# Two reordered queues around the last attention head: spatial-gating groups spread over VectorE's queue, one weight cast moved ahead on ScalarE's

## The chip, the cores and the metric

The kernel runs on one core of a Trainium2 chip, as one program with one queue per engine: TensorE (PE), VectorE (DVE), ScalarE (ACT), GpSimd (POOL) and SyncE (SP), which issues most of the DMAs. Semaphores are the only links between the queues. The metric is the device time of one execution in microseconds; less is better.

## What is computed

Two transformer-like blocks on a sequence of 512 tokens of width 1024, in float32. The first holds a pooling layer and a latent-attention layer. The second, in which the change lies, is:

```python
h = rms_norm(x, mix_norm_g) @ w_in            # -> q, k, v, forget gates, z
attn = forgetting_attention(q, k, v, log_f)   # 8 heads of width 64
sgu  = zu * (w_s(masked) @ layer_norm(zv) + b_s)   # 8 groups of width 64; zu, zv = split(gelu(z))
merged = concat([rms_norm(attn, g[:512]), rms_norm(sgu, g[512:])])
x = x + merged @ w_out
x = x + (silu(gate) * up) @ w_down            # feed-forward on rms_norm(x)
return rms_norm(x, final_norm_g)
```

## The kernel before

Every large product runs as three matmuls on split operands (a high and a low float32r part each; lines 2101 to 2103, the helper `three`). A weight tile of 128x1024 comes by DMA into one of two `raw` buffers. ScalarE casts it to its high part (`split_tile`, line 768), GpSimd subtracts to get the low part (line 700), and both lie in a ring of four slots. The cast of a tile waits until the tile four places before it has been used up (the semaphore `tile_used`, which TensorE raises behind the last matmul of a tile).

The order of work on each engine is written out by hand. The eight attention heads run in a loop over `h`. Behind the scores of a head, TensorE transposes the probabilities, ScalarE writes their high parts (line 991) and VectorE their low parts (`transposed_low`, line 1663), and `weigh_fox` multiplies by the values into bank 5, which VectorE copies to `attn` (line 1846). A "pair" is two heads, so pair 3 is complete after the last head.

The last head (h = 7) also carries the spatial gating. `sgu_mix` on TensorE makes the eight mixed groups. `gate_groups` on VectorE adds the bias and multiplies by `zu` (line 1801), one instruction for a group, reading a bank and `zu`. `sgu_mix((6, 7))` reuses a bank and so waits for the first two groups.

Behind the last head two square means are needed. That of the attention comes from `attn_square` on ScalarE (line 1113), `square_sum` on VectorE (line 1863, three sums in a row, the last of which raises `attn_summed`), and `mean` on TensorE (line 2125), whose result goes through a reciprocal (line 1875) and a square root (line 1166) to `attn_inv`. That of the gating branch comes from four "branch squares" on ScalarE (line 1158), a small reciprocal, a square root and four scalings of `zu` (line 1163).

TensorE multiplies the attention by the output weights in eight products m = 0 to 7 (`attn_product`). Tile n of the mix_out weights serves products 2n and 2n + 1 in their attention half. Products 0 to 3 wait with their last pair until behind the mean; products 4 to 6 follow; then come the first `branch_transposes`, which wait until VectorE has freed banks 6 and 7 by adding products 0 and 1 to x (lines 1891 and 1892, `attn_added` at 2). Product 7 and the rest of the transposes follow, and then the products of the gating half.

The weight tiles of these products are numbers 20 to 27 of the stage. `split_mix(24)` casts tile 24 into the slot of tile 20, which serves products 0 and 1:

```python
            def split_mix(i):

                split_tile("mix", 0, i - AHEAD)
...
                if not starts(turn, t, RING):
                    act.wait_ge(tile_used, turn * RING + (t - RING + 1))
...
                if pairs[-1] == AC - 1:
                    last.then_inc(tile_used if m % 2 else half_tile, 1)
```

Of the kernel before, what the change touches and what calls it, by code (L numbers as in the profile page):

```python
# [44 lines left out]
SGU_G, SGU_D = 8, 64  # L45
# [224 lines left out]
def build(nc, x_in, stream, columns, counts_in, positions, rows_in, w_s, stream_wide, spill, xg_spill, out):  # L270
    f32, f32r, i32 = mybir.dt.float32, mybir.dt.float32r, mybir.dt.int32
    ACT = mybir.ActivationFunctionType
    ALU = mybir.AluOpType
    X = mybir.AxisListType.X
    ctx = ExitStack()
    with ctx:
        def sem(name):
            return ctx.enter_context(nc.semaphore(name))
# [4 lines left out]
        def place(kib, name, shape, dtype=f32):  # L283

            with ExitStack() as s:
                if kib:
                    s.enter_context(nc.sbuf_tensor(f"below_{name}", [P, int(kib * 256)], f32))
                return s.enter_context(nc.sbuf_tensor(name, shape, dtype))

        def plain(ap):  # L290
            return ap.bitcast(f32)
# [90 lines left out]
        attn_sq, attn_sqsum = place(64, "attn_sq", [P, FOX_PAIRS, S]), place(72, "attn_sqsum", [P, S])  # L382
# [21 lines left out]
        def col(name, k=0):  # L404
            at = COLUMNS[name] + k
            return cols[:, at:at + 1]
# [56 lines left out]
        attn_squared, attn_summed, attn_mean, attn_prepared, attn_inv_done = (sem(n) for n in ("attn_squared", "attn_summed", "attn_mean", "attn_prepared", "attn_inv_done"))  # L463
# [286 lines left out]
        def _(act):  # L750
# [8 lines left out]
            def split_tile(stage, turn, j):  # L759

                t = TILE[stage] + j + AHEAD
                if isinstance(turn, int) and t >= N_TILES:
                    return
                act.wait_ge(tile_loaded[t % RAW], turn * (16 * RING // RAW) + 16 * (t // RAW + 1))
                if not starts(turn, t, RING):
                    act.wait_ge(tile_used, turn * RING + (t - RING + 1))
                width = WIDE if isinstance(turn, int) and t in WIDE_TILES else D
                act.activation(w_hi[:, t % RING, 0:width], raw[:, t % RAW, 0:width], ACT.Copy).then_inc(tile_hi, 1)  # L768
# [283 lines left out]
            def split_mix(i):  # L1052

                split_tile("mix", 0, i - AHEAD)
# [53 lines left out]
            def attn_high(pair):  # L1108
                act.wait_ge(fox.out, 2 * pair + 2)
                act.activation(attn_hi[:, pair, :], attn[:, pair, :], ACT.Copy, scale=col("out_norm", pair)).then_inc(attn_hi_done, 1)  # L1110

            def attn_square(pair):
                act.activation(attn_sq[:, pair, :], attn[:, pair, :], ACT.Square).then_inc(attn_squared, 1)
# [37 lines left out]
                attn_square(pair)  # L1151
            attn_high(FOX_PAIRS - 1)
            attn_square(FOX_PAIRS - 1)
            act.wait_ge(sgu_gated, SGU_G)
            for b in range(NB):
                if b:
# [4 lines left out]
            act.wait_ge(branch_inv_done, 1)  # L1161
            for b in range(NB):
                act.activation(zu[:, b, :], zu[:, b, :], ACT.Copy, scale=branch_inv[:, b:b + 1]).then_inc(branch_scaled, 1)
            split_mix(24)
            act.wait_ge(attn_prepared, 1)
            act.activation(attn_inv[:], attn_inv[:], ACT.Sqrt).then_inc(attn_inv_done, 1)
            split_mix(25)
# [139 lines left out]
        def _(dve):  # L1307
            own = [0]

            def settle(instruction):  # L1310

                own[0] += 1
                instruction.then_inc(steps, 1)
                dve.wait_ge(steps, own[0])
# [417 lines left out]
            def qk_evacuate(m):  # L1732
                dve.wait_ge(tile_used, MIXED["qk"[m % 2], m // 2] + 1)
                if m >= 2:
                    dve.wait_ge(qk_lo, m - 1)
                dve.scalar_tensor_tensor(qk_t[m % 2][:], bank[QK_BANK[m]][:], 1.0 if m % 2 else FOX_D ** -0.5, inv[:],
                                         ALU.mult, ALU.mult).then_inc(qk_ready, 1)

            def qk_low(m):
                hi, lo = ((fq_hi, fq_lo), (fk_hi, fk_lo))[m % 2]  # L1740
                dve.wait_ge(qk_hi, m + 1)
                dve.tensor_tensor(lo[:, m // 2, :], qk_t[m % 2][:], plain(hi[:, m // 2, :]), ALU.subtract).then_inc(qk_lo, 1)
# [46 lines left out]
            def attn_low(pair):  # L1789
                dve.wait_ge(attn_hi_done, pair + 1)  # L1790
                dve.scalar_tensor_tensor(attn_lo[:, pair, :], attn[:, pair, :], col("out_norm", pair), plain(attn_hi[:, pair, :]),
                                         ALU.mult, ALU.subtract).then_inc(attn_lo_done, 1)

            def gate_groups(groups):

                dve.wait_ge(z_gelu, 2)
                for g in groups:
                    dve.wait_ge(sgu_mixed, g // 2 * 2 + 2)
                    mine = zu[:, :, SGU_D * g:SGU_D * (g + 1)]
                    at = NB * SGU_D * (g % 2)  # L1800
                    dve.scalar_tensor_tensor(mine, bank[SGU_BANK[g // 2]][:, at:at + NB * SGU_D].rearrange("p (b d) -> p b d", b=NB),
                                             col("b_s", g), mine, ALU.add, ALU.mult).then_inc(sgu_gated, 1)

            qk_evacuate(2)
            peaks(fox, 0, 1.0, (0, 1, 2))
            normalise(fox, 0, f_prob, HEADS)
            qk_evacuate(3)
            for h in range(FOX_HEADS):
                transposed_low(fox, h, f_prob_t_hi, f_prob_t_lo, (0, 1))
                if h == 0:  # L1810
                    qk_low(2)
                    qk_low(3)
                if h in (1, 3):
                    qk_evacuate(h + 4)
                if h + 1 < FOX_HEADS:
                    peaks(fox, h + 1, 1.0, (0,))
                else:
                    gate_groups(range(4))
                transposed_low(fox, h, f_prob_t_hi, f_prob_t_lo, (2, 3))
                if h + 1 < FOX_HEADS:  # L1820
                    peaks(fox, h + 1, 1.0, (1, 2))
                    if h == 4:
                        dve.wait_ge(ln_in, 32)
                        for b in range(NB):
                            dve.scalar_tensor_tensor(zv[:, b, :], zv[:, b, :], moments[:, b, 0:1], ln_g[:],
                                                     ALU.subtract, ALU.mult).then_inc(ln_centred, 1)
                    if h == 6:
                        attn_low(2)
                    normalise(fox, h + 1, f_prob, HEADS)
                    if h == 5:  # L1830
                        dve.wait_ge(ln_rstd, 1)
                        dve.wait_ge(ln_centred, NB)
                        for b in range(NB):
                            dve.scalar_tensor_tensor(zv[:, b, :], zv[:, b, :], rstd[:, b:b + 1], ln_b[:],
                                                     ALU.mult, ALU.add).then_inc(zvn_ready, 1)
                else:
                    gate_groups(range(4, SGU_G))
                if h in (1, 3):
                    qk_low(h + 4)
                if h in (0, 2):  # L1840
                    qk_evacuate(h + 4)
                if h in (2, 4):
                    attn_low(h // 2 - 1)
                dve.wait_ge(fox.weighted, h + 1)
                rows = slice(FOX_D * (h % 2), FOX_D * (h % 2 + 1))
                dve.tensor_copy(attn[rows, h // 2, :], bank[5][rows, :]).then_inc(fox.out, 1)
                if h in (0, 2):
                    qk_low(h + 4)
                if h == 3:

                    dve.wait_ge(z_gelu, 1)
                    for b in range(NB):
                        t = dve.bn_stats(stats[:, b, :], zv[:, b, :])
                    settle(t)
                    for b in range(NB):
                        t = dve.bn_aggr(moments[:, b, :], stats[:, b:b + 1, :])
                    settle(t)
                    settle(dve.tensor_scalar(rstd[:], moments[:, :, 1], EPS, None, ALU.add))
                    dve.reciprocal(rstd[:], rstd[:]).then_inc(ln_prepared, 1)
            def square_sum(pair):  # L1860

                dve.wait_ge(attn_squared, pair + 1)
                return dve.tensor_tensor(attn_sqsum[:], attn_sq[:, 0, :] if pair == 1 else attn_sqsum[:], attn_sq[:, pair, :], ALU.add)

            settle(square_sum(1))
            settle(square_sum(2))
            attn_low(FOX_PAIRS - 1)
            square_sum(3).then_inc(attn_summed, 1)
            dve.wait_ge(attn_mean, 1)
            settle(dve.tensor_scalar(attn_inv[:], bank[5][:], 1.0 / D_ATTN, EPS, ALU.mult, ALU.add))  # L1870

# [935 lines left out]
```

## Time and profile before

| | |
|---|---|
| median of 3 runs | 1300.34 us (1299.59 to 1300.74) |
| the profiled execution | 1299.91 us, its span 1298.2 us |
| mean granted TensorE clock | 0.999 |
| TensorE busy | 1289.8 us, 99% of the span |
| VectorE, ScalarE, GpSimd busy | 67%, 46%, 36% |
| last head, its gating and the first transposes | about 889 to 914 us |

The span runs from the first to the last instruction on the core. The execution's own time is 1.7 us more than its span. All times of instructions below are microseconds from the span's start.

### The profile page before, as it was taken

Reading aid. Unit: us, or ns where it says so; the run is one execution under the profiler, and the core shown is the slowest. Engines: PE = TensorE matmul, PEld = TensorE weight load, DVE = VectorE, ACT = ScalarE, POOL = GpSimd, SP = SyncE. Lnnn points to the kernel's source line nnn. Section 1 sums busy time; section 2 is a strip of 40 time slices with the busy share of each in tenths; the row PEclk is TensorE's granted clock in tenths of the full one; section 3 lists DMA queues with packets and bytes.
Section 4 is the critical chain, followed back from the end, with each engine's and each line's share of the span. In section 5 each row is a group of like instructions: output and inputs, shape, how many; then the busy total and the mean of one; then the engine's idle time right before and its main releaser. Section 6 shows DMA issues by size and latency. Waiting matters only on the chain.

```text
span 1298.2 us, 17978 instructions
## 1 busy us (share of the span) xinstructions
PE 1289.8 (99%) x6934; PEld 1095.9 (84%) x6934; DVE 871.9 (67%) x1239; ACT 596.8 (46%) x989; POOL 461.3 (36%) x208
## 2 busy tenths in 40 slices
PE   9999999999999999999999999999999999999998
PEld 7888888898778888888888788898879999998886
DVE  7999726889292366665534574567989999985442
ACT  5223323435343465666733345568464444443223
POOL 2444544445444442443544343323430000015441
PEclk9999999999999999999999999999999999999999
DMA  4333423224722522325143345543323323323331
GB/s 164 98 98 106 123 88 97 77 85 139 274 84 89 145 55 77 82 68 210 49 162 98 115 147 147 132 114 114 98 66 130 98 99 118 111 83 113 114 96 67
DMA packets 47874, 143.64 MB, mean 111 GB/s; under 512 B 6032, under 2 KB 6032, under 8 KB 47024
## 3 DMA queue, kind: packets, MB, share of 16 engines
q1 hardware_dynamic: 43984, 129.88, 32.7%
q10 hardware_dynamic: 3808, 12.64, 2.8%
q8 instruction: 55, 0.90, 0.3%
q14 instruction: 27, 0.22, 0.1%
HBM read 121.46 MB, written 10.49 MB: 102 GB/s over the span
## 4 chain that ended last, share of the span: by engine, by line
PE 76%; issue 12%; POOL 6%; DVE 4%; ACT 2%; DMA 1%; POOLq 0%; SPq 0%; ACTq 0%
PE bank L2101 24%; PE bank L2103 23%; PE bank L2102 23%; POOL w_lo L700 6%; PE bank L2339 2%; PE bank L2328 1%; PE bank L2329 1%; DVE out_w L1400 0%; PE bank L2125 0%; DMA x<-x_in 0%; DVE out_t L1362 0%; DMA raw<-stream 0%; PE bank L2484 0%; PE bank L2485 0%; DVE y_lo L1366 0%
## 5 line engine op out<-in xcount | busy, mean ns | idle before, releaser
L700 POOL TENSOR_TENSOR w_lo<-raw,w_hi 128x1024 fp32r<-128x1024 f32 (+1 forms) x146 | 367.0, 2519 | 532.0 <-ACT w_hi L768 532.0
L768 ACT ACTIVATE w_hi<-raw 128x1024 fp32r<-128x1024 f32 x149 | 156.1, 1054 | 199.4 <-PE bank L2103 129.0
L745 POOL TENSOR_TENSOR w_lo<-raw,w_hi 128x1024 fp32r<-128x1024 f32 x22 | 53.6, 2439 | 263.0 <-DVE w_lo L1958 204.5
L2101 PE MATMUL bank<-pool_xg,w_hi 128*128 128x512 f32 x248 | 98.5, 397 | 0.2 <-POOL w_lo L700 0.2
L2102 PE MATMUL bank<-pool_xg,w_hi 128*128 128x512 f32 x248 | 98.1, 396 | 0.0
L2103 PE MATMUL bank<-pool_xg,w_lo 128*128 128x512 f32 x248 | 98.1, 395 | 0.0
L2101 PE MATMUL bank<-right,w_hi 128*128 128x256 f32 x336 | 94.4, 281 | 0.0
L2102 PE MATMUL bank<-right,w_hi 128*128 128x256 f32 x336 | 94.1, 280 | 0.0
L2103 PE MATMUL bank<-right,w_lo 128*128 128x256 f32 x336 | 94.1, 280 | 0.0
L2101 PE MATMUL bank<-y_hi,w_hi 128*128 128x512 f32 (+1 forms) x232 | 89.2, 385 | 0.0
L2102 PE MATMUL bank<-y_lo,w_hi 128*128 128x512 f32 (+1 forms) x232 | 89.0, 384 | 0.0
L2103 PE MATMUL bank<-y_hi,w_lo 128*128 128x512 f32 (+1 forms) x232 | 89.0, 383 | 0.0
L2040 DVE TENSOR_TENSOR act<-acts,act 128x512 fp32r<-128x512 f32 x22 | 47.6, 2166 | 51.1 <-ACT act L1226 51.1
L2101 PE MATMUL bank<-w_hi,act 128*128 128x512 f32 x176 | 70.1, 398 | 0.0
L2103 PE MATMUL bank<-w_hi,act 128*128 128x512 f32 x176 | 69.9, 397 | 0.0
L2102 PE MATMUL bank<-w_lo,act 128*128 128x512 f32 x176 | 69.5, 395 | 0.0
L2101 PEld LDWEIGHTS bank<-right,w_hi 128*128 128x128 f32 x336 | 63.2, 188 | 0.1
L2103 PEld LDWEIGHTS bank<-right,w_lo 128*128 128x128 f32 x336 | 63.3, 188 | 0.0
L2102 PEld LDWEIGHTS bank<-right,w_hi 128*128 128x128 f32 x336 | 63.2, 188 | 0.0
L2101 PE MATMUL bank<-mla_xg,w_hi 128*128 128x512 f32 x152 | 60.9, 400 | 0.0
L2102 PE MATMUL bank<-mla_xg,w_hi 128*128 128x512 f32 x152 | 60.1, 396 | 0.0
L2103 PE MATMUL bank<-mla_xg,w_lo 128*128 128x512 f32 x152 | 60.1, 395 | 0.0
(451 smaller groups left out, 3628.2 us busy)
## 6 DMA issues: line engine op xcount, KB each, us to landing
raw<-stream SPq DMA_DIRECT2D x187, 512.0 KB, 3.7
raw_x<-stream SPq DMA_DIRECT2D x18, 512.0 KB, 4.8
spill<-x ACTq DMA_DIRECT2D x2, 2048.0 KB, 8.1
xg_spill<-mla_xg ACTq DMA_DIRECT2D x2, 2048.0 KB, 12.0
rope_q<-turned_hl SPq DMA_DIRECT2D x64, 64.0 KB, 2.6
zx<-xg_spill SPq DMA_DIRECT2D x2, 1536.0 KB, 9.8
stacked<-fq SPq DMA_DIRECT2D x24, 128.0 KB
stacked<-fk SPq DMA_DIRECT2D x24, 128.0 KB
```

The source lines that it names most:

```text
L700: pool.tensor_tensor(w_lo[:, j % RING, 0:width], raw[:, j % RAW, 0:width], plain(w_hi[:, j % RING, 0:width]), ALU.subtract).then_inc(tile_ ...
L745: pool.tensor_tensor(w_lo[:, s, 0:D], raw[:, d % RAW, 0:D], plain(w_hi[:, s, 0:D]), ALU.subtract).then_inc(tile_lo, 1)
L768: act.activation(w_hi[:, t % RING, 0:width], raw[:, t % RAW, 0:width], ACT.Copy).then_inc(tile_hi, 1)
L2040: dve.tensor_tensor(act_lo[:, d % ACT_RING, :], acts[:, d, :], plain(act_hi[:, d % ACT_RING, :]), ALU.subtract).then_inc(act_lo_done, 1)
L2101: pe.matmul(target, a_hi, b_hi, start=start, stop=False)
L2102: pe.matmul(target, a_hi, b_lo, start=False, stop=False)
L2103: return pe.matmul(target, a_lo, b_hi, start=False, stop=stop)
L2328: pe.matmul(target, rope_q[:, g % 2, j, a], rope_k_hi[:, 0:n], start=False, stop=False)
L2329: last = pe.matmul(target, rope_q[:, g % 2, j, a], rope_k_lo[:, 0:n], start=False, stop=True)
L2339: last = pe.transpose(bank[3 + b % 2][:, P * (q - b):P * (q - b + 1)], source[:, ROW[q] + P * b:ROW[q] + P * (b + 1)], ident[:])
```

## The change

On VectorE the eight gate groups of the last head, before in two portions of four, come in four portions of two: ahead of the low parts (2, 3), behind them, behind the second square sum, and behind the third. The first square sum moves ahead of the copy of the last head. On ScalarE `split_mix(24)` moves from behind the four scalings of `zu` to a place ahead of the four branch squares. Nothing is added or taken away.

```diff
@@ ScalarE
             attn_high(FOX_PAIRS - 1)
             attn_square(FOX_PAIRS - 1)
+            split_mix(24)
             act.wait_ge(sgu_gated, SGU_G)
             for b in range(NB):
                 if b:
@@
             for b in range(NB):
                 act.activation(zu[:, b, :], zu[:, b, :], ACT.Copy, scale=branch_inv[:, b:b + 1]).then_inc(branch_scaled, 1)
-            split_mix(24)
             act.wait_ge(attn_prepared, 1)
@@ VectorE
+            def square_sum(pair):
+
+                dve.wait_ge(attn_squared, pair + 1)
+                return dve.tensor_tensor(attn_sqsum[:], attn_sq[:, 0, :] if pair == 1 else attn_sqsum[:], attn_sq[:, pair, :], ALU.add)
+
@@
                 else:
-                    gate_groups(range(4))
+                    gate_groups(range(2))
                 transposed_low(fox, h, f_prob_t_hi, f_prob_t_lo, (2, 3))
@@
                 else:
-                    gate_groups(range(4, SGU_G))
+                    gate_groups(range(2, 4))
+                    settle(square_sum(1))
@@
-            settle(square_sum(1))
             settle(square_sum(2))
+            gate_groups(range(4, 6))
             attn_low(FOX_PAIRS - 1)
             square_sum(3).then_inc(attn_summed, 1)
+            gate_groups(range(6, SGU_G))
             dve.wait_ge(attn_mean, 1)
```

ScalarE's queue behind the last head, before the change. `attn_sq` are the squares of the attention, `w_hi` is a weight cast, `junk,branch_sq` the branch squares:

```order
L1110 ACTIVATE attn<-attn,cols 128x512 [waits fox_head_out]
L1113 ACTIVATE attn_sq<-attn 128x512
L1158 ACTIVATE junk,branch_sq<-zu 128x512 [waits sgu_gated]
L1158 ACTIVATE junk,branch_sq<-zu 128x512 [waits branch_squared] x3
L1160 ACT_TABLE_LOAD
L1160 ACTIVATE branch_inv<-branch_inv 128x4 [waits branch_prepared]
L1163 ACTIVATE zu<-zu,branch_inv 128x512 [waits branch_inv_done]
L1163 ACTIVATE zu<-zu,branch_inv 128x512 x3
L768 ACTIVATE w_hi<-raw 128x1024 [waits tile_used,tile_loaded_0]
L1166 ACTIVATE attn_inv<-attn_inv 128x512 [waits attn_prepared]
```

The same place of ScalarE's queue in the changed kernel:

```order
L1110 ACTIVATE attn<-attn,cols 128x512 [waits fox_head_out]
L1113 ACTIVATE attn_sq<-attn 128x512
L768 ACTIVATE w_hi<-raw 128x1024 [waits tile_used,tile_loaded_0]
L1159 ACTIVATE junk,branch_sq<-zu 128x512 [waits sgu_gated]
L1159 ACTIVATE junk,branch_sq<-zu 128x512 [waits branch_squared] x3
L1161 ACT_TABLE_LOAD
L1161 ACTIVATE branch_inv<-branch_inv 128x4 [waits branch_prepared]
L1164 ACTIVATE zu<-zu,branch_inv 128x512 [waits branch_inv_done]
L1164 ACTIVATE zu<-zu,branch_inv 128x512 x3
L1166 ACTIVATE attn_inv<-attn_inv 128x512 [waits attn_prepared]
```

The cast with its wait on `tile_used` now stands ahead of the branch squares and of both square roots.

VectorE's queue from the second half of the last head's low parts to the mean, before the change. `zu` rows are gate groups, `attn_sqsum` rows the three sums, the COPY is that of the last head:

```order
L1801 SCALAR_TENSOR_TENSOR zu<-bank,cols,zu 128x4x64 [waits sgu_mixed] x3
L1663 TENSOR_TENSOR f_prob_t<-bank,f_prob_t 128x256 [waits fox_head_prob_t_hi]
L1663 TENSOR_TENSOR f_prob_t<-bank,f_prob_t 128x128 [waits fox_head_prob_t_hi]
L1801 SCALAR_TENSOR_TENSOR zu<-bank,cols,zu 128x4x64 [waits sgu_mixed,z_gelu]
L1801 SCALAR_TENSOR_TENSOR zu<-bank,cols,zu 128x4x64 [waits sgu_mixed] x3
L1846 COPY attn<-bank 64x512 [waits fox_head_weighted]
L1863 TENSOR_TENSOR attn_sqsum<-attn_sq 128x512 [waits attn_squared]
L1863 TENSOR_TENSOR attn_sqsum<-attn_sqsum,attn_sq 128x512 [waits attn_squared,dve_steps]
L1791 SCALAR_TENSOR_TENSOR attn<-attn,cols 128x512 [waits attn_hi_done,dve_steps]
L1863 TENSOR_TENSOR attn_sqsum<-attn_sqsum,attn_sq 128x512 [waits attn_squared]
L1870 TENSOR_SCALAR attn_inv<-bank 128x512 [waits attn_mean]
```

The same place in the changed kernel, from behind the low parts on:

```order
L1801 SCALAR_TENSOR_TENSOR zu<-bank,cols,zu 128x4x64 [waits sgu_mixed,z_gelu]
L1801 SCALAR_TENSOR_TENSOR zu<-bank,cols,zu 128x4x64 [waits sgu_mixed]
L1807 TENSOR_TENSOR attn_sqsum<-attn_sq 128x512 [waits attn_squared]
L1852 COPY attn<-bank 64x512 [waits fox_head_weighted,dve_steps]
L1807 TENSOR_TENSOR attn_sqsum<-attn_sqsum,attn_sq 128x512 [waits attn_squared]
L1801 SCALAR_TENSOR_TENSOR zu<-bank,cols,zu 128x4x64 [waits sgu_mixed,z_gelu,dve_steps]
L1801 SCALAR_TENSOR_TENSOR zu<-bank,cols,zu 128x4x64 [waits sgu_mixed]
L1791 SCALAR_TENSOR_TENSOR attn<-attn,cols 128x512 [waits attn_hi_done]
L1807 TENSOR_TENSOR attn_sqsum<-attn_sqsum,attn_sq 128x512 [waits attn_squared]
L1801 SCALAR_TENSOR_TENSOR zu<-bank,cols,zu 128x4x64 [waits sgu_mixed,z_gelu]
L1801 SCALAR_TENSOR_TENSOR zu<-bank,cols,zu 128x4x64 [waits sgu_mixed]
L1872 TENSOR_SCALAR attn_inv<-bank 128x512 [waits attn_mean]
```

The first sum stands ahead of the copy, and groups 4 and 5 stand between the second sum and the low part of pair 3. On TensorE, GpSimd and SyncE no instruction moves.

## Rows read from the trace of the kernel before

**Rows 1.** The page, busy time of each engine over the span.

```profile
PE 1289.8 (99%) x6934; PEld 1095.9 (84%) x6934; DVE 871.9 (67%) x1239; ACT 596.8 (46%) x989; POOL 461.3 (36%) x208
```

**Rows 2.** Who PE waited for, over the span: total us, times, longest.

```profile
PE bank L2215 <- DVE ones L1475: 1.1, 1, 1.1
...
PE bank L2125 <- DVE attn_sqsum L1863: 0.3, 1, 0.3
```

**Rows 3.** Timeline, PE: start, duration, line, tiles, count, idle before.

```profile
896.00 0.38 PE L2101 MATMUL bank<-f_prob_t,fv 128*128 128x256 f32 x1
...
900.75 0.40 PE L2103 MATMUL bank<-attn,w_lo 128*128 128x512 f32 x1
901.42 1.10 PE L2125 MATMUL bank<-attn_sqsum,ones 128*128 128x512 f32 x2 [0.27 <-DVE attn_sqsum L1863]
...
903.51 0.39 PE L2103 MATMUL bank<-attn,w_lo 128*128 128x512 f32 x1
...
913.32 0.40 PE L2103 MATMUL bank<-attn,w_lo 128*128 128x512 f32 x1
913.65 1.06 PE L2568 MATMUL bank<-ident,zu 128*128 128x128 f32 x8
```

**Rows 4.** Timeline, ACT, from the attention squares to the second cast.

```profile
895.25 1.66 ACT L1113 ACTIVATE attn_sq<-attn 128x512 f32<-128x512 f32 x3
...
899.62 0.62 ACT L1158 ACTIVATE junk<-zu 128x512 f32<-128x512 f32 x1
...
902.61 1.28 ACT L1160 ACT_TABLE_LOAD   x1
...
904.14 2.56 ACT L1163 ACTIVATE zu<-zu,branch_inv 128x512 f32<-128x512 f32 x4
906.61 1.04 ACT L768 ACTIVATE w_hi<-raw 128x1024 fp32r<-128x1024 f32 x1
907.56 0.61 ACT L1166 ACTIVATE attn_inv<-attn_inv 128x512 f32<-128x512 f32 x1
908.08 1.04 ACT L768 ACTIVATE w_hi<-raw 128x1024 fp32r<-128x1024 f32 x1
```

**Rows 5.** Timeline, DVE, from the gate groups to the third sum.

```profile
893.96 1.66 DVE L1801 SCALAR_TENSOR_TENSOR zu<-bank,cols,zu 128x256 f32<-128x256 f32 x4 [2.45 <-ACT zu L1106]
895.53 0.61 DVE L1663 TENSOR_TENSOR f_prob_t<-bank,f_prob_t 128x256 fp32r<-128x256 f32 x2
...
897.74 0.69 DVE L1846 COPY attn<-bank 64x512 f32<-64x512 f32 x1
898.47 0.69 DVE L1863 TENSOR_TENSOR attn_sqsum<-attn_sq 128x512 f32<-128x512 f32 x1
...
899.92 0.75 DVE L1791 SCALAR_TENSOR_TENSOR attn<-attn,cols 128x512 fp32r<-128x512 f32 x1
900.59 0.69 DVE L1863 TENSOR_TENSOR attn_sqsum<-attn_sqsum,attn_sq 128x512 f32<-128x512 f32 x1
```

**Rows 6.** Timeline, POOL: the casts of tiles 23, and 24 with 25.

```profile
895.43 2.40 POOL L700 TENSOR_TENSOR w_lo<-raw,w_hi 128x1024 fp32r<-128x1024 f32 x1 [8.07 <-ACT w_hi L768]
907.73 5.23 POOL L700 TENSOR_TENSOR w_lo<-raw,w_hi 128x1024 fp32r<-128x1024 f32 x2 [9.90 <-ACT w_hi L768]
```

**Rows 7.** Timeline, DVE, from the reciprocal to the second addition.

```profile
903.58 3.32 DVE L1875 RECIPROCAL attn_inv<-attn_inv 128x512 f32<-128x512 f32 x1
908.20 0.69 DVE L1891 TENSOR_TENSOR mixed<-bank,attn_inv 128x512 f32<-128x512 f32 x1 [1.30 <-ACT attn_inv L1166]
908.93 1.76 DVE L1892 TENSOR_TENSOR x<-mixed,x 128x512 f32<-128x512 f32 x1
...
911.32 2.19 DVE L1892 TENSOR_TENSOR x<-mixed,x 128x512 f32<-128x512 f32 x1
```

**Rows 8.** Windows at the span's end: busy us by engine, PEclk, DMA.

```profile
1292.00:1293.00 1.00, 0.88 (x4) 0.38 (x2) 1.00 (x3) 0.09 (x1) 0.00 (x0) 1.00 0.00 0
...
1295.00:1296.00 1.00, 0.00 (x0) 0.00 (x0) 0.07 (x1) 0.10 (x1) 0.00 (x0) 0.77 0.05 20
```

More of the change, by code:

```diff
@@ L1859, in _ @@
                     dve.reciprocal(rstd[:], rstd[:]).then_inc(ln_prepared, 1)
-            def square_sum(pair):
-                dve.wait_ge(attn_squared, pair + 1)
-                return dve.tensor_tensor(attn_sqsum[:], attn_sq[:, 0, :] if pair == 1 else attn_sqsum[:], attn_sq[:, pair, :], ALU.add)
-            settle(square_sum(1))
             settle(square_sum(2))
+            gate_groups(range(4, 6))
             attn_low(FOX_PAIRS - 1)
             square_sum(3).then_inc(attn_summed, 1)
+            gate_groups(range(6, SGU_G))
             dve.wait_ge(attn_mean, 1)
```

## The prediction

> **What bounds the kernel now.** I read the page first, for the busy shares. TensorE works in 99% of the span [rows 1], so time can only come from its gaps or go into new ones. The list of who it waited for shows how few gaps there are. The longest in the whole span is 1.1 us at the very start, and the only one near the change is 0.3 us for the third square sum [rows 2]. Then I read the timelines of four engines between 890 and 915 us, since the change moves no work of TensorE, only what stands ahead of what it waits for. Two waits matter there.
>
> The first is the mean at 901.42, behind the sum that ends at 900.59 + 0.69 = 901.28 [rows 3, 5]. The matmul ahead of it starts at 900.75, and such matmuls follow each other in about 0.23 (three of them make a pair's 0.70), so TensorE arrives at about 900.98 and loses 0.44. The second is the first transposes at 913.65. The last matmul starts at 913.32, so TensorE arrives at 913.55 and loses 0.10. What it waits for is the addition of product 1, which ends at 911.32 + 2.19 = 913.51 [rows 3, 7]. So ahead of the transposes the chain through ScalarE's square root and VectorE's additions is just in time: it has 0.1 us less than nothing to spare, and a delay in it goes to TensorE in full.
>
> **Step 1, the low parts.** Four gate groups take 895.53 - 893.96 = 1.57, or 0.39 each [rows 5]. With two in place of four the low parts start 0.78 earlier, at 894.75. `weigh_fox` for blocks 2 and 3, which starts at 896.00 [rows 3], can then start some 0.3 earlier, where the mixing ahead of it ends. TensorE is then 0.3 sooner at the mean, where it waits anyway. Worth: 0 as long as the sum comes later.
>
> **Step 2, the first sum ahead of the copy.** Gate groups 2 and 3 follow the low parts and end at about 896.15. The sum needs two attention squares. The three start at 895.25, about 0.52 apart, so the second ends at 896.39 [rows 4]. Alone, the sum takes 0.69 [rows 5]. But GpSimd casts tile 23 from 895.43 to 897.83 [rows 6], and before the change no instruction of VectorE with two inputs from SBUF stood in that stretch (gates, low parts and the copy read a bank). What such an instruction does beside a cast is shown by the additions to x: the one at 908.93 ends at 910.69, 0.56 behind the end of a cast that ran from 907.73 for 2.40; the one at 911.32 ends at 913.51, 0.55 behind GpSimd's end at 912.96 [rows 6, 7]. The sum would so end at 897.83 + 0.55 = 898.38 and not at 897.1. The bounds are 0.69 for no effect and 1.96 for the full wait. I take the full wait, since it is the nearest row in form.
>
> The Trainium skill states the rule, in "SBUF — State Buffer", section "Who interferes with whom": a VectorE instruction with two SBUF inputs shares a read port with a GpSimd instruction that reads SBUF, and whichever comes second stands still until the first is done. The two additions agree (1.76 and 2.19 us). By that rule the first sum ends behind the cast. Its rule for one SBUF input leaves the gates and the copy alone.
>
> **Step 3, up to the mean.** The copy starts at 898.41, against 897.74 [rows 5]. Behind it come the second sum (0.73 later, as the copy and the first sum stand now), the wait for it (0.72), two gates (0.78), the low part of pair 3 (0.67, from 899.92 to 900.59) and the third sum (0.69): 898.41 + 3.59 = 902.00, against 901.28 [rows 5]. The mean moves by 0.72, from 901.42 to 902.14. Groups 6 and 7 lie behind the third sum, beside the mean (1.10) [rows 3]. They cost nothing.
>
> **Step 4, the cast ahead of the branch squares.** This is the large term. The cast needs the slot of tile 20, which product 1 frees behind the mean with the matmul at 903.51 + 0.39 = 903.90, so 2.48 behind the mean's start [rows 3]. The branch squares start at 899.62 today [rows 4], so the cast is put ahead of work that could run 4 us before the cast may. Queued behind it on ScalarE are the four squares, the table load, a square root, four scalings and the square root of `attn_inv`; VectorE waits for both roots, and TensorE for VectorE. With the mean at 902.14 the slot is free at 904.62, and the cast runs at 904.66. The next instruction follows 0.95 later (as 907.56 - 906.61): squares at 905.61. From there to the end of the scalings takes 906.61 - 899.62 = 6.99 [rows 4], so the root of `attn_inv` starts at 912.60, against 907.56: later by 5.04. The reciprocal of 3.32 on VectorE [rows 7] starts when the squares are done, about 908.9. It ends at 912.2, hidden by the scalings.
>
> **Step 5, the additions.** The first product is scaled at 908.20 + 5.04 = 913.24, and its addition starts at 913.97. GpSimd's cast of tile 25 becomes ready behind ScalarE's (908.08 + 5.04 + 1.04, and 0.08 as at 907.73): 914.24 [rows 4, 6, 7]. The addition is 0.27 ahead, takes its 0.69 undisturbed and ends at 914.66, where before it took 1.76. The cast follows and ends 2.27 later (912.96 - 910.69), at 916.93. The second addition would start at 915.3 and ends behind the cast, at 917.48. The transposes start 0.14 later, at 917.62, against 913.65: **3.97 us**. TensorE arrives at 913.55 + 0.72 = 914.27 and stands for 3.35.
>
> Behind the transposes the third addition waits for the cast of tile 26. The two low parts that follow end at about 921.7. TensorE, with product 7 between (12 matmuls, 2.8), needs them at about 921.3 and 921.7. That is worth 0 to 0.5; I take 0.1. The earlier cast of tile 24 brings tile 26 from memory sooner, but no row shows TensorE waiting for a tile here: 0.
>
> **Sum:** 4.07, say 4.1. On the profiled execution's 1299.91 that gives 1304.0. The median of the runs shown is 0.43 above that execution, which would give 1304.4. I forecast 1304.3.
>
> **Rivals.** A measurement of this kernel can tell about 0.2%, 2.6 us, from no change.
>
> *Clock falls (0.24).* At the span's end TensorE stops at 1292.88, and the granted clock is 0.77 of full in the slice from 1295 [rows 8], so it fell from 2.4 to 1.2 GHz some 2.7 us after the last matmul. The new gap of 3.35 is longer; nothing else in this trace stands so long. Against it: a few matmuls before or behind may keep the level. No row shows the return. Each microsecond of work at the lower level loses half of it; between 0 and 2.8 (all of product 7 at twice its time), I take 1.7: +5.8, 1305.7 to 1306.1. The Trainium skill says the same in "TensorE: Matmul & The Clock Gate", section "Part 1: The HAM clock gate": an idle TensorE goes back to half its clock. The trace agrees at the span's end only.
>
> *One of the two collisions stays away (0.14).* If the first sum is free, the third ends at about 900.8, 1.2 earlier than worked out: +2.9. If the second addition is free, it ends at 916.0: +2.6. About 1302.6 to 1303.2.
>
> *Neither collides, the other side (0.09).* The two additions lose 1.07 + 1.50 = 2.57 us to GpSimd now [rows 7]. The cast of tile 24 moves from 907.73 to about 905.7, where VectorE only waits. If the additions pass undisturbed and the first sum too, this pays back most of ScalarE's wait: 4.1 - 1.2 - 1.5 = 1.4, so 1301.3 to 1301.7, not to be told from no change. It decides below 2.6 us of delay at the transposes. Against it: the second addition falls well inside the cast.
>
> *The first addition loses the race (0.07).* The 0.27 by which it is ahead is small. Behind the cast of 25 it ends at 917.2, the second addition behind that of 26 at about 920.0: +6.5, 1306.4 to 1306.8.
>
> *ScalarE's wait doesn't take effect (0.02).* Only then do the earlier low parts and sums bring something, at most the 0.44 and 0.10 of the two gaps. The order in the queue with its wait on `tile_used` speaks against it.
>
> **The numbers.** The forecast itself has 0.44 (1303.5 to 1305.2). Within 0.2% fall the case without collisions and a third of the one before it: 0.14. Faster: 0.02. Slower: 0.84. The range leaves out the case without collisions and the far ends of the clock's fall: 1302.3 to 1307.2.
>
> **What the changed profile would show.** The first sum (now line 1807) at 896.4 with about 1.9 us; the mean at 902.1; ScalarE idle for some 4 us ahead of a cast at 904.7, released by TensorE; branch squares at 905.6; the root of `attn_inv` at 912.6; the first addition 0.69 long and the second about 2.1; a gap of 3 us or more ahead of the transposes. The prediction is wrong if ScalarE's cast starts before 904, or if the transposes start before 916.3. Granted clock below 1.00 around 918 would show the fall.

## The result, and the profile after

The changed kernel takes 1305.82 us in the median of 6 runs (1304.98 to 1306.27), against 1300.47 for the kernel before on the same chip. The ratio is 1.0039, with a 95% interval of 1.0029 to 1.0049. It is slower by some 5 us.

The profiled execution took 1306.03 us, with a span of 1304.3. Two rows of the page: busy time, and TensorE's granted clock by slices.

```profile
PE 1290.7 (99%) x6934; PEld 1096.5 (84%) x6934; DVE 874.4 (67%) x1239; ACT 597.1 (46%) x989; POOL 461.7 (35%) x208
PEclk9999999999999999999999999999999999999999
```

TensorE does the same work [rows 1]; what grew is its waiting. Who PE waited for, over the span (total us, times, longest):

```profile
PE bank L2570 <- DVE x L1894: 3.2, 1, 3.2
PE bank L2103 <- ACT out_parts L859: 1.6, 1, 1.6
PE bank L2127 <- DVE attn_sqsum L1807: 1.4, 1, 1.4
```

The first and third lie in the changed place: the first transposes and the mean. The second lies at about 300 us, far ahead of it. TensorE's instructions lie 0.1 us later than in the profile of before at 282 us, 1.7 behind this wait and 2.0 from 492 on, and the whole last head comes 2.06 us later. The long activation that ends ahead of the gate groups (`zu<-zu`, line 1106) starts at 894.07 and not at 892.01. Below, "from the anchor" means from the start of this instruction, which stands ahead of everything that the change moves.

ScalarE, timeline, from the last attention square to the casts of tiles 25 and 26:

```profile
901.84 0.62 ACT L1113 ACTIVATE attn_sq<-attn 128x512 f32<-128x512 f32 x1
906.81 1.06 ACT L768 ACTIVATE w_hi<-raw 128x1024 fp32r<-128x1024 f32 x1 [4.35 <-PE bank L2105]
907.77 0.62 ACT L1159 ACTIVATE junk<-zu 128x512 f32<-128x512 f32 x1
...
914.76 0.62 ACT L1166 ACTIVATE attn_inv<-attn_inv 128x512 f32<-128x512 f32 x1
915.29 1.99 ACT L768 ACTIVATE w_hi<-raw 128x1024 fp32r<-128x1024 f32 x2
```

ScalarE stands for 4.35 us with nothing to do, ahead of the cast, until TensorE frees tile 20's slot. Everything queued behind it is late: compare the squares, now 13.70 from the anchor, with 7.61 in [rows 4].

VectorE, timeline, for the sums and the additions, and then GpSimd's casts of tiles 23, 25 and 26:

```profile
898.49 1.96 DVE L1807 TENSOR_TENSOR attn_sqsum<-attn_sq 128x512 f32<-128x512 f32 x1 [0.28 <-ACT attn_sq L1113]
900.48 0.69 DVE L1852 COPY attn<-bank 64x512 f32<-64x512 f32 x1
...
903.38 0.69 DVE L1807 TENSOR_TENSOR attn_sqsum<-attn_sqsum,attn_sq 128x512 f32<-128x512 f32 x1
903.99 0.87 DVE L1801 SCALAR_TENSOR_TENSOR zu<-bank,cols,zu 128x256 f32<-128x256 f32 x2
...
916.14 0.69 DVE L1894 TENSOR_TENSOR x<-mixed,x 128x512 f32<-128x512 f32 x1
916.75 0.68 DVE L1893 TENSOR_TENSOR mixed<-bank,attn_inv 128x512 f32<-128x512 f32 x1
917.47 2.12 DVE L1894 TENSOR_TENSOR x<-mixed,x 128x512 f32<-128x512 f32 x1
```

```profile
897.49 2.41 POOL L700 TENSOR_TENSOR w_lo<-raw,w_hi 128x1024 fp32r<-128x1024 f32 x1 [8.08 <-ACT w_hi L768]
...
916.41 5.42 POOL L700 TENSOR_TENSOR w_lo<-raw,w_hi 128x1024 fp32r<-128x1024 f32 x2 [6.07 <-ACT w_hi L768]
```

The first sum takes 1.96 us where it took 0.69 [rows 5], and ends at 900.45, 0.55 behind the end of GpSimd's cast (897.49 + 2.41 = 899.90). The first addition starts 0.27 ahead of the cast and takes 0.69, and it is the cast that takes longer (2.63 for the first of the two casts in the row above, in place of 2.41). The second addition is held up by the cast. TensorE, timeline, at its two waits:

```profile
902.43 0.39 PE L2105 MATMUL bank<-attn,w_lo 128*128 128x512 f32 x1
904.22 1.10 PE L2127 MATMUL bank<-attn_sqsum,ones 128*128 128x512 f32 x2 [1.40 <-DVE attn_sqsum L1807]
...
916.12 0.40 PE L2105 MATMUL bank<-attn,w_lo 128*128 128x512 f32 x1
919.73 1.06 PE L2570 MATMUL bank<-ident,zu 128*128 128x128 f32 x8 [3.21 <-DVE x L1894]
```

The transposes start 25.66 from the anchor, against 913.65 - 892.01 = 21.64 before [rows 3]: 4.02 us later. This lag is kept to the end: 2.06 + 4.02 makes the 6.1 by which the span grew.

### The profile page after: what moved, and what is told of

It reads as the page before. It is cut to its first block, busy times and chain, and to the rows that moved or that the text cites. A ratio compares the mean times of both kernels' runs of the same rounds, so it can differ in the third digit from the quotient of the medians.

```text
span 1304.3 us, 17979 instructions
## 1 busy us (share of the span) xinstructions
PE 1290.7 (99%) x6934; PEld 1096.5 (84%) x6934; DVE 874.4 (67%) x1239; ACT 597.1 (46%) x989; POOL 461.7 (35%) x208
## 4 chain that ended last, share of the span: by engine, by line
PE 73%; issue 13%; POOL 7%; ACT 2%; DVE 2%; DMA 1%; POOLq 0%; SPq 0%; ACTq 0%
PE bank L2103 23%; PE bank L2105 23%; PE bank L2104 23%; POOL w_lo L700 7%; PE bank L2341 2%; PE bank L2330 1%; PE bank L2331 1%; DMA x<-x_in 0%; PE bank L2127 0%; DMA raw<-stream 0%; ACT w_hi L768 0%; PE bank L2486 0%; PE bank L2487 0%; ACT pool_xg L803 0%; DVE zv L1839 0%
```

## The experiments

Each was timed beside the kernel before on the same chip. The table has times from the anchor in one profiled execution each, and the medians. "Gating" is the start of the gating half's first product (`bank<-sgu`), "FFN mean" that of the mean in the feed-forward part. The ratios are not those of the medians: for e1_cast_only the medians alone would give 1.0032.

| kernel | mean | squares | root | transposes | gating | FFN mean | median, minus before (us) | ratio (95%) |
|---|---|---|---|---|---|---|---|---|
| before | 9.41 | 7.61 | 15.55 | 21.64 | 26.13 | 60.03 | | |
| the change | 10.15 | 13.70 | 20.69 | 25.66 | 30.15 | 64.06 | +5.35 | 1.0039 (1.0029 to 1.0049) |
| c0_same | 9.42 | 7.62 | 15.57 | 21.66 | 26.16 | 60.09 | +0.02 | 1.0000 (0.9991 to 1.0009) |
| a1_change_again | 10.16 | 13.71 | 20.70 | 25.67 | 31.72 | 66.29 | +5.36 | 1.0038 (1.0024 to 1.0052) |
| e1_cast_only | 9.41 | 12.96 | 19.96 | 24.92 | 30.96 | 64.89 | +4.18 | 1.0042 (1.0029 to 1.0056) |
| e2_vector_only | 10.16 | 10.83 | 18.79 | 24.83 | 29.33 | 63.24 | +4.17 | 1.0034 (1.0022 to 1.0046) |
| e3_sum_behind_copy | 9.44 | 12.99 | 20.00 | 24.96 | 31.01 | 64.93 | +4.94 | 1.0036 (1.0022 to 1.0050) |
| e4_casts_behind | 10.15 | 13.69 | 20.69 | 24.23 | 28.73 | 68.03 | +7.59 | 1.0057 (1.0043 to 1.0071) |
| e6_two_then_six | 9.41 | 7.61 | 15.55 | 21.64 | 26.13 | 60.04 | -0.23 | 1.0000 (0.9991 to 1.0009) |
| e7_late_pair_ahead | 10.94 | 9.57 | 17.52 | 23.62 | 28.11 | 62.67 | +2.27 | 1.0015 (1.0006 to 1.0024) |
| e8_product_ahead | 10.15 | 13.71 | 20.70 | 25.73 | 30.49 | 65.37 | +5.34 | 1.0038 (1.0025 to 1.0052) |
| e5_two_gaps | 8.99 | 7.62 | 14.60 | 21.04 | 26.27 | 60.14 | +0.37 | 1.0000 (0.9991 to 1.0009) |

**c0_same: the kernel before once more.** No instruction is changed.

> The kernel before, unchanged in every instruction. My theory (both reordered queues cost about 4 us at the first transposes, and the rest of the measured 5.3 is a difference that arises ahead of the last head and isn't caused by the change) expects the ratio at 1.000 and the profiled execution's last head anywhere between 0 and 2 us later than in the first profile, since the same program should show the same wandering. The rival (the change in some way moves the earlier stages) expects the earlier stages to agree with the first profile within 0.3 us.

The ratio is 1.0000, and every time from the anchor agrees within 0.06 us. The anchor itself lies at 892.32, and over all profiles between 891.25 (e1_cast_only) and 894.07. The earlier stages, which are the same in all of them, so wander by up to 2.8 us between executions, and the 2.06 of the first profile lies within that: it can't be put down to the change. What makes them wander was not looked into.

**a1_change_again: the changed kernel once more.**

> The changed kernel once more, beside the others of this call. Theory: +4.0 us behind the last head's start, and the earlier stages anywhere between 0 and 2 us of the first profile; ratio 1.003 to 1.004. Rival (earlier stages are moved by the change): the earlier stages again 2.0 us later, and +6.

The anchor is at 893.19, 0.88 ahead of the first profile's, as the theory allows. Nor does it go with the change: it is earliest in e1_cast_only (891.25), and at 893.49 in e5_two_gaps, which takes no longer than before. But the rest is not what I expected: the transposes start at 25.67 as in the first profile, yet the gating products start 1.57 later and the FFN mean 2.23 later. The windows of this profile (PE busy us comes behind the window's length, and the granted clock ahead of the last two numbers) show why.

```profile
916.00:918.00 2.00, 0.00 (x0) 0.00 (x0) 1.97 (x2) 0.41 (x1) 2.00 (x1) 1.00 0.00 0
919.00:920.00 1.00, 1.00 (x9) 1.00 (x9) 0.96 (x2) 0.47 (x1) 1.00 (x1) 0.92 0.47 111
920.00:921.00 1.00, 1.00 (x4) 0.72 (x4) 1.00 (x1) 0.79 (x2) 0.94 (x1) 0.50 0.83 303
921.00:922.00 1.00, 1.00 (x4) 0.81 (x3) 1.00 (x2) 0.00 (x0) 0.00 (x0) 0.50 0.28 111
922.00:923.00 1.00, 1.00 (x4) 0.81 (x3) 1.00 (x3) 0.00 (x0) 0.00 (x0) 0.50 0.77 188
923.00:924.00 1.00, 1.00 (x5) 0.77 (x5) 0.96 (x2) 0.00 (x0) 0.00 (x0) 0.87 0.75 303
924.00:925.00 1.00, 1.00 (x11) 0.91 (x10) 0.14 (x1) 0.25 (x1) 0.00 (x0) 1.00 0.08 33
```

TensorE stood from 915.5 to 918.86, and when it had work again the clock went to 0.50, its level of 1.2 GHz, and came back in the slice from 923. Timeline, TensorE, the matmuls there:

```profile
920.12 0.63 PE L2104 MATMUL bank<-attn,w_hi 128*128 128x512 f32 x1
920.55 0.63 PE L2105 MATMUL bank<-attn,w_lo 128*128 128x512 f32 x1
920.98 0.63 PE L2103 MATMUL bank<-attn,w_hi 128*128 128x512 f32 x1
...
923.41 0.40 PE L2103 MATMUL bank<-attn,w_hi 128*128 128x512 f32 x1
923.65 0.40 PE L2104 MATMUL bank<-attn,w_hi 128*128 128x512 f32 x1
```

They follow each other in 0.43 us and not in 0.23. Eight such steps make 1.6, about the 1.57. In the first profile of the same program the clock stayed at 1.00 behind the same gap:

```profile
918.00:920.00 2.00, 0.27 (x3) 0.30 (x4) 2.00 (x2) 0.00 (x0) 2.00 (x2) 1.00 0.00 0
920.00:921.00 1.00, 1.00 (x10) 0.96 (x9) 0.96 (x2) 0.60 (x2) 1.00 (x1) 1.00 0.81 119
921.00:922.00 1.00, 1.00 (x6) 0.80 (x5) 1.00 (x1) 0.67 (x2) 0.83 (x1) 1.00 0.87 328
```

The other 0.66 of the 2.23 is a second fork in the road, apart from the clock: at 948.17 VectorE's square sum of the FFN norm (line 1329) takes 2.89 beside a cast, where in the first profile another instruction met it, and TensorE waits 0.6 for `ffn_xg`. The profile of e7_late_pair_ahead has the same 0.6, at full clock.

**e1_cast_only: the cast moved, VectorE as before.**

```diff
             attn_square(FOX_PAIRS - 1)
+            split_mix(24)
             act.wait_ge(sgu_gated, SGU_G)
...
-            split_mix(24)
             act.wait_ge(attn_prepared, 1)
```

> Only the weight cast of tile 24 goes ahead of the branch squares; VectorE's order is that of before. Theory (ScalarE stands for the slot of tile 20, and this alone makes most of the loss): mean where it was, 10.4 us behind the last head's copy chain as before; ScalarE idle about 4 us, branch squares 5.3 us later, root of attn_inv 4.3 later, second addition about 2.1 long beside a cast, transposes 3.2 to 3.3 us later against their own mean than before: +3.3 us. Rival (the gate portions and the early sum carry the loss): under +1 us.

Transposes 3.28 later, as the theory says. ScalarE's squares are 5.35 later and the root 4.41. The clock fell behind the gap in this profile, which adds 1.55 up to the gating products. The cast's place alone so costs 3.28 of the 4.02 at the transposes. That is not yet its share of the loss, since the next run costs nearly as much without it.

**e2_vector_only: VectorE's order changed, the cast as before.** The edit is the VectorE part of the change alone.

> Only VectorE's order is changed; the cast of tile 24 stays behind the scalings. Theory as recorded before the result would give the mean 0.7 later and no more: about +0.7 us. A new theory from the changed kernel's trace: the branch squares wait for all eight gate groups, and groups 6 and 7 now lie behind the third sum, so the squares start 3.2 us later than before even with no cast ahead of them, and the transposes come about 3.2 us later: +3.2 us. Each part alone then costs about as much as the other, and both together 4.0, not 6.5.

The new theory holds, and the recorded step 3 of the prediction falls for this kernel: 3.19 us at the transposes. Timeline, ScalarE and then VectorE:

```profile
900.44 0.62 ACT L1113 ACTIVATE attn_sq<-attn 128x512 f32<-128x512 f32 x1
903.49 0.63 ACT L1158 ACTIVATE junk<-zu 128x512 f32<-128x512 f32 x1 [2.44 <-DVE zu L1801]
```

```profile
901.98 0.69 DVE L1807 TENSOR_TENSOR attn_sqsum<-attn_sqsum,attn_sq 128x512 f32<-128x512 f32 x1
902.58 0.87 DVE L1801 SCALAR_TENSOR_TENSOR zu<-bank,cols,zu 128x256 f32<-128x256 f32 x2
```

ScalarE stands for 2.44 us until the last two gate groups are done, since the first branch square waits for all eight. The squares start at 10.83 from the anchor, 3.22 later than before. The median is 1 us above the 3.2 expected, while this profile, with the clock at 1.00, is not. Three of the six runs have a mean clock of 0.998 and take 1305.0 to 1306.1 us; the three others, this one among them, take 1303.0 to 1304.0.

**e7_late_pair_ahead: as e2, with groups 6 and 7 ahead of the third sum.**

```diff
             settle(square_sum(2))
-            gate_groups(range(4, 6))
+            gate_groups(range(4, SGU_G))
             attn_low(FOX_PAIRS - 1)
             square_sum(3).then_inc(attn_summed, 1)
-            gate_groups(range(6, SGU_G))
```

> VectorE's new order without the cast's move, but with groups 6 and 7 ahead of the third sum beside 4 and 5. Theory (the branch squares wait for the eighth group, wherever it stands): squares 1.9 us later than before, not 3.2; mean 1.5 later; transposes and whole +1.9 us. Rival (only the mean counts): +1.5 or, if the early sum's collision is all that matters, +0.7.

The squares move with the eighth group, to 9.57 (+1.96), and the transposes with the squares (+1.98), while the mean is later than in e2 (10.94 against 10.16). So the chain through the eighth group sets the end, not the mean. The cost is 1.2 us less than in e2: that much of e2's 3.19 comes from the place of groups 6 and 7 behind the third sum, and the other 1.98 from the rest of VectorE's new order.

**e3_sum_behind_copy: the changed kernel with the first sum back behind the copy.**

```diff
                     gate_groups(range(2, 4))
-                    settle(square_sum(1))
...
+            settle(square_sum(1))
             settle(square_sum(2))
```

> The changed kernel with the first square sum back behind the last head's copy. Theory (the sum stands still until GpSimd's cast is through, and the copy behind it pays): the copy comes 1.0 us sooner behind the gates than in the changed kernel, the first sum loses only what is left of the cast, the mean is 0.6 to 0.8 us sooner, and the whole is about 0.7 us under the changed kernel: +3.3 us on before. Rival (the sum's place doesn't matter): equal to the changed kernel, +4.0 or more.

Timeline, VectorE:

```profile
897.70 0.69 DVE L1851 COPY attn<-bank 64x512 f32<-64x512 f32 x1 [0.40 <-PE bank L2105]
898.42 1.12 DVE L1807 TENSOR_TENSOR attn_sqsum<-attn_sq 128x512 f32<-128x512 f32 x1
```

The copy now runs beside the cast and the sum loses only the rest of it (1.12). The mean is 0.71 sooner than in the changed kernel, the transposes 0.70. Timing alone would not show this: here too the clock fell, and the medians of e3 and of the change differ by less than their intervals.

**e4_casts_behind: the changed kernel with the casts of tiles 25 and 26 behind the high parts of the gating branch.**

```diff
-            split_mix(25)
-            split_mix(26)
             for c in range(SC):
                 act.wait_ge(branch_t, c + 1)
...
+            split_mix(25)
+            split_mix(26)
             split_mix(27)
```

> The changed kernel with the casts of tiles 25 and 26 behind the four high parts of the gating branch, so that GpSimd casts nothing beside the additions of products 0 and 1. Theory (the second addition's length is GpSimd's cast): second addition 0.69 us in place of 2.12, transposes 1.5 us sooner than in the changed kernel: +2.5 us on before, if no tile comes late (tile 25 should be ready 0.8 us ahead of need). Rival (the long addition has another cause, or late tiles take the gain): second addition still over 2 us, or a wait of TensorE for a weight tile, +4 or more.

The cause of the long addition is shown: without a cast beside it the second addition takes 0.69 (timeline, VectorE), and the transposes come 1.43 sooner.

```profile
916.09 0.69 DVE L1894 TENSOR_TENSOR x<-mixed,x 128x512 f32<-128x512 f32 x1
```

But the kernel is the slowest of all. Who PE waited for in it:

```profile
PE bank L2103 <- DVE ffn_xg L1319: 3.7, 2, 3.1
PE bank L2570 <- DVE x L1894: 1.8, 1, 1.8
```

The casts of 25 and 26 now run beside the later additions, of which three take 2.2 to 2.6 us, and ScalarE waits 5.35 us for tile 27 from memory. VectorE is behind when the FFN part starts, TensorE stands 3.1 us there, and the clock falls at the end of that gap. The rival's price was right, but neither of its two signs came: the second addition is short, and TensorE waits for no weight tile. What it waits for is VectorE's lost time, to which the late tile 27 adds, since its cast meets the third of the long additions.

**e8_product_ahead: the changed kernel with product 7 ahead of the first transposes.**

```diff
                 else:
-                    pe.wait_ge(branch_scaled, NB)
-                    pe.wait_ge(attn_added, 2)
-                    branch_transposes((0, 1))
                     pe.wait_ge(attn_prepared, 1)
                 attn_product(m, range(AC))
+            pe.wait_ge(branch_scaled, NB)
+            pe.wait_ge(attn_added, 2)
+            branch_transposes((0, 1))
             branch_transposes((2, 3))
```

> The changed kernel with product 7 ahead of the first transposes, so that TensorE works through most of the gap in which it stood 3.4 us; the chain of ScalarE and VectorE is as in the changed kernel. Theory A (TensorE's clock falls in part of the executions because of the long gap, and the eight slow matmuls behind it cost 1.6 us there): gap ahead of the transposes 0.5 us, a second one of about 2.5 ahead of the next transposes, full clock throughout, gating products no sooner than in the changed kernel's undisturbed execution: +4.0 us, and the times no longer split into two heaps. Theory B (the excess over 4.0 us comes from the earlier stages): the split and the median of +5.3 stay.

The gap ahead of the transposes shrank to 0.5 us, and the second one was 2.3. But the clock fell behind the second one, where I had expected full clock throughout:

```profile
921.00:922.00 1.00, 0.19 (x2) 0.20 (x3) 1.00 (x3) 0.00 (x0) 0.00 (x0) 1.00 0.58 33
922.00:923.00 1.00, 1.00 (x7) 0.76 (x7) 1.00 (x2) 0.50 (x1) 0.00 (x0) 0.72 0.57 221
923.00:924.00 1.00, 1.00 (x5) 0.90 (x4) 0.96 (x3) 0.57 (x2) 0.00 (x0) 0.50 0.67 270
```

So theory A's remedy doesn't work: behind two shorter gaps close together the clock fell here as well. Theory B isn't supported either: counted from the anchor the transposes are 4.09 late, the gating products 4.36 and the FFN mean 5.34, so this profile's excess lies behind the gap. The five runs took 1305.07 to 1306.80, all with a mean clock of 0.997 or 0.998, and show no two heaps.

**e6_two_then_six: groups 0 and 1 ahead of the low parts, the six others together behind them.**

```diff
-                    gate_groups(range(4))
+                    gate_groups(range(2))
...
-                    gate_groups(range(4, SGU_G))
+                    gate_groups(range(2, SGU_G))
```

> The kernel before with gate groups 0 and 1 ahead of the low parts and the six others together behind them; sums and casts as before. Theory: low parts 0.8 us sooner, TensorE at the mean 0.3 us sooner, where it waits for the third sum in any case; all eight groups done at the old time, so branch squares too: 0.0 us. Rival (earlier low parts bring a gain): -0.3 us, to be seen as a mean 0.3 us sooner.

Nothing moves from the mean on, in any of the columns. The earlier low parts only lengthen TensorE's wait at the mean, from 0.27 to 0.67 (timeline, TensorE):

```profile
902.10 1.10 PE L2125 MATMUL bank<-attn_sqsum,ones 128*128 128x512 f32 x2 [0.67 <-DVE attn_sqsum L1863]
```

**e5_two_gaps: an attempt at a better kernel.** The third sum ahead of the low part of pair 3, and the cast of tile 24 behind the root.

```diff
-            attn_low(FOX_PAIRS - 1)
             square_sum(3).then_inc(attn_summed, 1)
+            attn_low(FOX_PAIRS - 1)
...
-            split_mix(24)
             act.wait_ge(attn_prepared, 1)
             act.activation(attn_inv[:], attn_inv[:], ACT.Sqrt).then_inc(attn_inv_done, 1)
+            split_mix(24)
             split_mix(25)
```

> The kernel before with the two gaps of TensorE attacked where they arise: the third square sum ahead of the low part of pair 3, and the cast of tile 24 behind the root of attn_inv. Theory A: mean 0.44 us sooner, root 0.6 sooner, second addition ends 0.1 or more ahead of TensorE's arrival, transposes 0.5 us sooner: -0.5 us, no more than a measurement can tell. Theory B (the later cast delays tile 26 from memory and with it the high parts queued behind it): first transposes 0.5 us sooner, the next ones not, or later: 0 to +0.7 us.

Theory B: mean 0.42 and transposes 0.60 sooner, and all of it given back by the gating products (26.27 against 26.13): the transposes ahead of them wait 0.33 for VectorE's low parts, whose high parts stand on ScalarE behind the cast of tile 26, and that cast waits 5.61 for its tile from memory. No measurable difference. No version tried beats the kernel before.

## Why the prediction was right

- **The direction and the main term.** The sum gave 4.1 us, of which 3.97 at the transposes; measured, from the anchor, 4.02 and 4.03 in two profiles. ScalarE's wait ahead of the cast is 4.35 us, the squares start 6.09 later (worked out 5.99), the root 5.14 later (5.04).
- **Step 1**, nothing from the earlier low parts: e6_two_then_six shows 0.00.
- **Step 2**, the sum beside the cast: 1.96 us, as worked out. e3_sum_behind_copy shortens it to 1.12 and takes 0.71 away at the mean.
- **Step 3**, the mean later by 0.72: 0.74 and 0.75. The sentence that groups 6 and 7 cost nothing is true only because the cast already holds ScalarE longer. With the cast in its old place ScalarE stands 2.44 us for them and VectorE's order costs 3.19 (e2_vector_only), 1.2 of it from the place of these two groups (e7_late_pair_ahead). I had not looked at who waits for the eighth group, and that the sum came out in spite of it is luck.
- **Step 4.** e1_cast_only shows the cast's place alone at 3.28. The two reorderings, 3.28 and 3.19 alone, make 4.02 together, since both hold up the same squares and the longer wait covers the shorter. What VectorE's part adds to the cast's is the 0.74 at the mean, behind which the slot of tile 20 comes free: 3.28 + 0.74 = 4.02.
- **Step 5.** The first addition 0.69, ahead of the cast; the second 2.12; e4_casts_behind makes it 0.69. The later waits, taken at 0.1, were 0.0 in the first profile.
- **What the forecast lacked.** The median of 1305.8 is 1.5 us above it, outside the 1303.5 to 1305.2 that the forecast itself was given and inside the 1305.7 to 1306.1 of the rival of the falling clock (0.24, 1.7 us). That rival is no alternative to the forecast but an addition in part of the executions: in the first profile no fall, in the second 1.57. With the fork in the FFN norm (0.66) the same program so costs 4.03 or 6.26 us behind the anchor, in the two profiles taken; the medians of +5.35 and +5.36 lie between. Nor is the clock the whole of it: the first profiled execution took 1306.03 us without a fall, 4.0 us behind the anchor and 2.06 ahead of it.
- **How often the clock falls** can be read only roughly from the mean clock of each run, which also holds the span's end. It is below 0.999 in 1 of the 85 runs of before, c0_same, e6_two_then_six and e5_two_gaps, and in 6 of the 11 of the changed kernel. That misses falls such as that in the profile of a1_change_again, whose run has 0.999. The times of the changed kernel's runs overlap (1305.0 to 1306.5 below 0.999, 1305.0 to 1307.5 at or above it). How the 1.5 us divides between the clock, the fork in the FFN norm and the earlier stages stays open.
- The other rivals did not come: both collisions took place in both profiles, and the first addition won its race in both (0.69).

## What to carry to other kernels

Before an instruction with a wait is moved forward in an in-order queue, ask when its wait can end, and what stands behind it that could have run by then: here a cast that nobody needed early stood 4.35 us ahead of the squares on which the next stage hung. When work is deferred, look for whoever waits for its last piece, not only its first. A gap on TensorE can cost more than its length (here 1.57 us more in one profile of two), so its price differs between executions of the same program: compare places in the profile from a common anchor, several profiles of each.

## What the runs showed of the hardware

The granted clock fell from 1.00 to 0.50, so from 2.4 to 1.2 GHz, behind gaps of 3.2 us (a1_change_again, e1_cast_only, e3_sum_behind_copy), at the end of one of 3.1 us (e4_casts_behind, at the FFN part) and behind one of 2.3 us with one of 0.5 shortly ahead (e8_product_ahead). It stayed at 1.00 behind 3.2 us in the first profile of the change, behind 2.4 us in e2_vector_only and behind 2.2 us in e7_late_pair_ahead. So the length of the gap alone doesn't tell in one execution. At the transposes the fall came when TensorE was already at work again (in a1_change_again in the slice from 919, with the work back at 918.86). At the lower level matmuls with 512 columns start every 0.43 us, against 0.23.

VectorE's instruction with both inputs in SBUF ended some 0.55 us behind GpSimd's cast where it started while one ran (1.96, 2.12, 1.12 us in place of 0.69). Where it started first it took 0.69, and the cast 2.63 in place of 2.41. The Trainium skill states in "SBUF — State Buffer", section "Who interferes with whom", that a VectorE instruction with two SBUF inputs contends with a GpSimd instruction that reads SBUF. The trace agrees; the 0.55 us is this trace's. The earlier stages of one and the same program wandered by up to 2.8 us between profiles.
